# The rows of x for the dilation-16 tiles are requested by GpSimd's queue instead of SyncE's

## The chip, the cores and the metric

The kernel runs on the eight cores of one Trainium2 chip, the same program on each, with no traffic between them. Each core computes 256 of the 2048 tokens. The metric is device time in microseconds (us) of the slowest core; the time before is a median of 386.33 us over three runs (384.96 to 388.27).

## The reference, cut to what matters

One layer with two parallel mixers on x (2048 tokens by 1024 features):

```
h = x * (1 + scale(c)) + shift(c)
[q, k, v | z_attn | u_x, g_b, g_c, z_conv | g_A, g_B] = h W_in + b_in
branch A: causal windowed attention in three groups of 4 heads, dilation 1, 4 and 16; outputs mixed by their denominators
branch B: g_b * conv3(g_c * u_x) * silu(z_conv), projected
x <- LayerNorm(alpha * x + gate(c) * ((sigmoid(g_A) y_A + sigmoid(g_B) y_B) W_out + b_out))
```

In the group of dilation 16 a token attends to all earlier tokens of its residue mod 16, so every core needs x of the whole sequence for it.

## The kernel before, in words

All products of the projections are made in three parts: a weight tile is rounded by ACT to a high part (`w_hi`), and the rest (`w_lo`) is found by DVE or by GpSimd (called a split here, line L475); TensorE multiplies high by high (L615), then by the low part of h (L617), then low by high (L620). The order of TensorE's work is a list, `SEQ_PE`, written out by `plan()`. Its items have a kind and numbers: `ux`, `gc`, `gb` and so on are the projections ("fills"), and between them stand the pieces of attention. TensorE raises the semaphore `item_done` by one after each item. ACT, DVE and GpSimd run through the same list, each with its part of each item, and `splits_after(n)` says which splits of weights stand behind item n. SyncE's queue (SP) holds the DMA requests, sorted by the item that frees the target.

Keys and values of dilation 16 are not stored. Instead, for tile a of `G3_TILES` (0 to 7, two residues each), item S (`scores_of_far`, L718) multiplies the queries, already carried through the key weights, by the transposed rows of x (`x3t_in`); T turns the probabilities; V (`weigh_far`, L770) multiplies them by the rows of x themselves (`x3_in`); X turns that result back. `x3t_in` and `x3_in` lie in `flow` and hold two residues each, 2 x 512 KB, with no second copy: the rows for tile a+1 can be requested when S (for `x3t_in`) or V (for `x3_in`) of tile a is done, and S or V of tile a+1 waits for them to land. In the trace's names the DRAM tensors `x3_t` and `x3` appear as in_x_t and in_x. Two or three fills stand between S of one tile and S of the next.

Weight tiles come in pairs of 1 MB into `w_raw`, which has room for five pairs. Their requests stand in the same SP list:

```python
for pair in range(PAIR0 + AHEAD, NPAIR):
    jobs.append((freed_at(pair), 0, "weights", pair))
...
for frees, _, what, n in sorted(jobs):
```

GpSimd's part in this stretch is a loop over `SEQ_PE` with nothing but its splits: each waits for `hi_done` of its tile, i.e. for ACT.

Of the kernel before, what the change touches and what calls it, by code (L numbers as in the profile page):

```python
# [99 lines left out]
G3_TILES, G1_TILES, G2_TILES = range(0, 8), range(8, 16), range(16, 24)  # L100
# [69 lines left out]
SEQ_PE = plan()  # L170
POS = {(it.kind, it.a, it.b): n for n, it in enumerate(SEQ_PE)}
# [95 lines left out]
def splits_after(pos):  # L267
    return [s for s in range(len(SPLITS)) if SPLIT_AFTER[s] == pos]


def build(nc, w_all, w_ada_t, xt_ext, x3_t, x3, x_own, cols_h, consts_h, b_out, ln_g, ln_b, out):
# [4 lines left out]
    with ExitStack() as top:  # L276
        def sem(name):
            return top.enter_context(nc.semaphore(name))
# [38 lines left out]
        x3t_in = flow[:, 0:2 * D].rearrange("p (r k j) -> p r k j", r=2, k=KT)  # L317
        x3_in = flow[:, 2 * D:4 * D].rearrange("p (r d) -> p r d", r=2)
# [66 lines left out]
        item_done = sem("item_done")  # L385
# [9 lines left out]
        cols_in, consts_in = sem("cols_in"), sem("consts_in")  # L395
        x3t_sem = [sem(f"x3t_in{r}") for r in range(2)]
        x3_sem = [sem(f"x3_in{r}") for r in range(2)]
        acc_free = [sem(f"acc_free{b}") for b in range(NACC)]
        hi_done = sem("hi_done")
        lo_dve, lo_pool = sem("lo_dve"), sem("lo_pool")  # L400
# [71 lines left out]
        def split_lo(eng, tt_op, s, done):  # L472
            t = TILES[SPLITS[s]]
            eng.wait_ge(hi_done, s + 1)
            tt_op(raw_tile(t, w_lo), raw_tile(t, w_raw), hi_tile(t).bitcast(F32), ALU.subtract).then_inc(done, 1)  # L475
# [8 lines left out]
        def natural(a):  # L484
            return a.rearrange("p (i r) -> p r i", r=DIL2)

        def late(a, first):
            return a[:, 0:LATE].rearrange("p (r i) -> p r i", r=DIL2)[:, :, first:P]
# [14 lines left out]
        with nc.Block() as block:  # L503
            @block.sync
            def _(sp):

                jobs = []
                for pair in range(PAIR0 + AHEAD, NPAIR):
                    jobs.append((freed_at(pair), 0, "weights", pair))
                for r in range(DIL3):  # L510
                    jobs.append((POS["S", r // 2 - 1, 0] if r >= 2 else -1, 1, "x3t", r))
                    jobs.append((POS["V", r // 2 - 1, 0] if r >= 2 else POS["S", 1, 0], 2, "x3", r))
                for i in range(KT):
                    jobs.append((POS["zc", i - 2, 0] + 1 if i >= 2 else POS["V", G3_TILES.stop - 1, 0], 3, "gate_w", i))
                jobs.append((max(POS["V", NATT - 2, 0], POS["zc", KT - 1, 0] + 1), 3, "ln_rows", 0))
# [22 lines left out]
                for pair in range(PAIR0, PAIR0 + AHEAD):  # L538
# [3 lines left out]
                    if pair == PAIR0 + 1:  # L542
                        sp.dma_start(consts[:, P:NCONST], consts_h[:, P:NCONST]).then_inc(consts_in, 16)
                sp.wait_ge(summed, 2 * KT)
                for frees, _, what, n in sorted(jobs):
                    if what == "gate_w":
                        sp.wait_ge(item_done, frees + 1)
# [51 lines left out]
            @block.gpsimd  # L599
            def _(pool):  # L600
                nc.gpsimd.memset(kb_rows, 0.0).then_inc(rows_zeroed, 1)
                for k in range(KT):
                    pool.wait_ge(h_lo_done, k + 1)
                    nc.gpsimd.tensor_copy(natural(h_lo[:, k]), late(lr[:, k % X_ROOM], P - PART // DIL2)).then_inc(nat_lo, 1)  # L604
                for n in range(len(SEQ_PE)):
                    for s in splits_after(n):
                        if ON_POOL[s]:
                            split_lo(pool, nc.gpsimd.tensor_tensor, s, lo_pool)

            @block.tensor  # L610
            def _(pe):
# [95 lines left out]
                def scores_of_far(a):  # L707
                    if a >= 2:
                        pe.wait_ge(biased, a - 1)
                    to = score[:, a % 2]  # L710
                    if a == 0:
                        pe.wait_ge(qt_act, KT)
                        pe.wait_ge(qt_dve, KT)
                    for r in range(2):
                        pe.wait_ge(x3t_sem[r], 16 * (a + 1))
                    for k in range(KT):
                        for r in range(2):
                            mm = nc.tensor.matmul(to[r * HEAD:(r + 1) * HEAD, 0:J3], qx[:, k, 2 * a + r], x3t_in[:, r, k],  # L718
                                                  start=(k == 0), stop=(k == KT - 1), skip_group_check=True)
                    return mm  # L720
# [39 lines left out]
                def weigh_far(a):  # L760
                    pe.wait_ge(pt_ready, a + 1)
                    pt = prob_t[:, a % 2]
                    if a:
                        for half in range(2):
                            pe.wait_ge(px_staged[half], a)
                    for r in range(2):
                        pe.wait_ge(x3_sem[r], 16 * (a + 1))
                    for half in range(2):
                        for r in range(2):
                            mm = nc.tensor.matmul(outp[r * R3:(r + 1) * R3, half], pt[:, r * R3:(r + 1) * R3],  # L770
                                                  x3_in[:, r, half * 512:(half + 1) * 512], start=True, stop=True,
                                                  skip_group_check=True)
                    return mm
# [786 lines left out]
```

## Time and profile before

| | |
|---|---|
| median of three runs | 386.33 us |
| the profiled execution, slowest core | 386.88 us |
| its span on the slowest core (core 5) | 385.1 us |
| spans of the eight cores | 378.0 to 385.1 us |
| TensorE busy, of the span | 92% |
| VectorE / ScalarE / GpSimd busy | 66% / 55% / 16% |
| DMA moved | 84.68 MB, mean 220 GB/s |

All stretches below are in us from the start of the span of core 5. An engine's idle time matters only where TensorE, which is busy for nine tenths of the span, ends up waiting for it. The eight dilation-16 tiles lie between 92 and 205 us.

### The profile page before, as it was taken

The numbers are of one execution on the slowest core, as the hardware profiler recorded it, in microseconds if no ns is written. First come the engines' busy times: TensorE is split into PE (matmuls) and PEld (weight loads), VectorE is DVE, ScalarE is ACT, GpSimd is POOL, SyncE is SP. The second block draws the span as 40 slices with busy tenths as digits, with TensorE's granted clock in tenths as the row PEclk, the third lists the DMA queues.
The fourth block names the chain that finished last, engine by engine and source line by source line (L and its number), as shares of the span: only waits on it lengthen the run. The fifth ranks groups of instructions, "written<-read, shape, count | busy, mean of one in ns | idle before, by whom it ended". The sixth has DMA issues, their size and how long they took to land.

```text
span 385.1 us, 7280 instructions; the slowest of 8 cores (378.0 to 385.1 us)
## 1 busy us (share of the span) xinstructions
PE 354.9 (92%) x2843; PEld 318.7 (83%) x2843; DVE 254.8 (66%) x440; ACT 210.0 (55%) x357; POOL 62.0 (16%) x34
## 2 busy tenths in 40 slices
PE   7789989899979999999899999878999999999991
PEld 6688978788878878977678699768999999999880
DVE  4686767636842148574787646797854895867866
ACT  2466559749344354555566349765855765433711
POOL 0012213404122022041040202020211220000000
PEclk9899999999989999999999999968999999999998
DMA  8999999818999999994655386655784748745002
GB/s 206 328 321 335 329 302 335 279 29 244 255 264 259 294 306 265 277 310 161 214 160 167 111 248 245 217 171 148 230 226 172 247 183 230 277 148 192 2 0 109
DMA packets 23992, 84.68 MB, mean 220 GB/s; under 512 B 2276, under 2 KB 3220, under 8 KB 23832
## 3 DMA queue, kind: packets, MB, share of 16 engines
q1 hardware_dynamic: 23816, 84.17, 69.9%
q8 instruction: 23, 0.38, 0.4%
q14 instruction: 9, 0.07, 0.1%
q10 hardware_dynamic: 144, 0.07, 0.1%
HBM read 83.15 MB, written 1.08 MB: 219 GB/s over the span
## 4 chain that ended last, share of the span: by engine, by line
PE 60%; DMA 15%; DVE 11%; ACT 6%; issue 3%; SPq 3%; DVEq 0%; ACTq 0%
PE acc L615 13%; PE acc L617 12%; PE acc L620 12%; DMA w_raw<-in_w_all 9%; DMA flow<-in_x_t 6%; PE score L718 4%; PE score L944 3%; PE outp L770 2%; PE acc L896 2%; PE acc L883 1%; PE outp L944 1%; PE acc L667 1%; DVE flow L1198 1%; DVE xr L1175 1%; DVE wide L1354 1%
## 5 line engine op out<-in xcount | busy, mean ns | idle before, releaser
L475 DVE TENSOR_TENSOR w_lo<-w_raw,w_hi 128x1024 fp32r<-128x1024 f32 x63 | 82.6, 1321 | 49.9 <-ACT w_hi L966 49.3
L966 ACT CAST w_hi<-w_raw 128x1024 fp32r<-128x1024 f32 x83 | 85.8, 1047 | 47.6 <-DMA w_raw<-in_w_all 22.6
L475 POOL TENSOR_TENSOR w_lo<-w_raw,w_hi 128x1024 fp32r<-128x1024 f32 x21 | 51.5, 2455 | 201.9 <-ACT w_hi L966 201.9
L615 PE MATMUL acc<-h_hi,w_hi 128*128 128x256 f32 (+2 forms) x432 | 67.1, 300 | 0.0
L615 PEld LDWEIGHTS acc<-h_hi,w_hi 128*128 128x128 f32 x432 | 57.7, 196 | 9.3 <-issue 8.6
L617 PE MATMUL acc<-h_lo,w_hi 128*128 128x256 f32 (+2 forms) x432 | 62.9, 290 | 0.0
L620 PE MATMUL acc<-h_hi,w_lo 128*128 128x256 f32 (+2 forms) x432 | 61.4, 285 | 0.0
L617 PEld LDWEIGHTS acc<-h_lo,w_hi 128*128 128x128 f32 x432 | 57.9, 196 | 0.0
L620 PEld LDWEIGHTS acc<-h_hi,w_lo 128*128 128x128 f32 x432 | 56.6, 192 | 0.0
L972 ACT ACTIVATE prob<-prob,neg_m 128x128 f32<-128x128 f32 (+2 forms) x24 | 10.9, 456 | 44.8 <-DVE neg_m L1252 44.8
L718 PE MATMUL score<-flow,wide 128*64 128x128 f32 x256 | 16.8, 286 | 3.7 <-DMA flow<-in_x_t 3.7
L718 PEld LDWEIGHTS score<-flow,wide 128*64 128x64 f32 x256 | 14.8, 143 | 5.1 <-issue 5.0
L604 POOL CAST h_lo<-lr 128x384 fp32r<-128x384 f32 x8 | 10.0, 1255 | 49.6 <-DVE lr L1172 49.6
L1175 DVE SCALAR_TENSOR_TENSOR xr<-u,cols,xr 128x256 f32<-128x256 f32 x16 | 16.0, 1000 | 0.6
L1133 ACT ACTIVATE wide<-acc,cols 128x256 f32<-128x256 f32 x16 | 7.6, 474 | 16.1 <-PE acc L620 16.1
L770 PE MATMUL outp<-flow,prob_t 128*64 128x512 f32 x64 | 15.5, 605 | 0.0
L1198 DVE CUSTOM_DVE_ANT_0 flow<-flow,c_row,cols 128x1024 f32<-128x1024 f32 x10 | 14.6, 1456 | 0.9 <-DMA flow<-in_w_ada_t 0.9
L667 PE MATMUL acc<-cv_hi,w_hi 128*128 128x256 f32 x48 | 8.3, 314 | 6.2 <-ACT cv_hi L1013 6.2
L1354 DVE TENSOR_SCALAR wide<-acc,mod 128x128 f32<-128x128 f32 x32 | 10.9, 405 | 4.7 <-PE acc L883 4.7
L1172 DVE TENSOR_TENSOR lr<-xr,cv_hi 128x768 fp32r<-128x768 f32 (+1 forms) x16 | 13.2, 822 | 0.7 <-ACT cv_hi L1013 0.6
L667 PEld LDWEIGHTS acc<-cv_hi,w_hi 128*128 128x128 f32 x48 | 6.7, 205 | 7.8 <-ACT cv_hi L1013 4.7
L1098 ACT ACTIVATE wide<-acc,mod 128x128 f32<-128x128 f32 x32 | 12.0, 455 | 1.8 <-PE acc L883 1.7
(199 smaller groups left out, 586.2 us busy)
## 6 DMA issues: line engine op xcount, KB each, us to landing
w_raw<-in_w_all SPq DMA_DIRECT2D x40, 1024.0 KB, 7.3
flow<-in_x_t SPq DMA_DIRECT2D x16, 512.0 KB, 7.5
flow<-in_x SPq DMA_DIRECT2D x16, 512.0 KB, 6.8
wide<-in_w_ada_t SPq DMA_DIRECT2D x12, 512.0 KB, 14.1
flow<-in_w_ada_t SPq DMA_DIRECT2D x12, 512.0 KB, 6.2
w_raw<-in_w_all SPq DMA_DIRECT2D x8, 512.0 KB, 15.1
xr<-in_xt_ext SPq DMA_DIRECT2D x8, 384.0 KB, 13.0
wide<-in_x_own SPq DMA_DIRECT2D x1, 1024.0 KB, 10.7
```

The costliest lines, as they stand in the source:

```text
L475: tt_op(raw_tile(t, w_lo), raw_tile(t, w_raw), hi_tile(t).bitcast(F32), ALU.subtract).then_inc(done, 1)
L615: nc.tensor.matmul(to, w[0](k), x[0](k), start=(first and k == 0), stop=False, skip_group_check=True)
L617: nc.tensor.matmul(to, w[0](k), x[1](k), start=False, stop=False, skip_group_check=True)
L620: mm = nc.tensor.matmul(to, w[1](k), x[0](k), start=False, stop=(last and k == n - 1), skip_group_check=True)
L667: return nc.tensor.matmul(to, toks if u.values else w, w if u.values else toks, start=(first_of_bank and k == 0 and step == 0), stop=(k == ...
L718: mm = nc.tensor.matmul(to[r * HEAD:(r + 1) * HEAD, 0:J3], qx[:, k, 2 * a + r], x3t_in[:, r, k], start=(k == 0), stop=(k == KT - 1), skip_ ...
L770: mm = nc.tensor.matmul(outp[r * R3:(r + 1) * R3, half], pt[:, r * R3:(r + 1) * R3], x3_in[:, r, half * 512:(half + 1) * 512], start=True, ...
L944: mm = nc.tensor.matmul(y_ps[tt][half], toks, (hi, hi, lo)[step][:, half * 512:(half + 1) * 512], start=(k == 0 and step == 0), stop=(k == ...
L966: nc.scalar.copy(hi_tile(t), raw_tile(t, w_raw)).then_inc(hi_done, 1)
L1175: return nc.vector.scalar_tensor_tensor(out=o, in0=a, scalar=s, in1=b, op0=op0, op1=op1)
L1198: nc.vector.tensor_tensor_reduce(out=w, in0=w, in1=c_row[:], scale=1.0, scalar=b, op0=ALU.mult, op1=ALU.add, accum_out=to).then_inc(summed, 1)
L1354: nc.vector.tensor_scalar(px_rows(it.a, k), src[:, j * P:(j + 1) * P], mod[:, k:k + 1], mod[:, KT + k:KT + k + 1], ALU.mult, ALU.add).then ...
```

## The change

The requests of residues 2 to 15 leave SP's list and go to GpSimd's loop. After items S and V of tiles 0 to 6, GpSimd waits for the item and then issues the two requests of the next tile, ahead of the splits that stand behind that item. These 28 requests have four semaphores of their own (`x3t_next`, `x3_next`), since two queues may not count on one; TensorE waits on them from tile 1 on. The rows of tile 0 stay with SP.

```diff
@@ semaphores
+        x3t_next = [sem(f"x3t_next{r}") for r in range(2)]
+        x3_next = [sem(f"x3_next{r}") for r in range(2)]
@@ SP's list
                 for r in range(DIL3):
-                    jobs.append((POS["S", r // 2 - 1, 0] if r >= 2 else -1, 1, "x3t", r))
-                    jobs.append((POS["V", r // 2 - 1, 0] if r >= 2 else POS["S", 1, 0], 2, "x3", r))
+                    if r < 2:
+                        jobs.append((-1, 1, "x3t", r))
+                        jobs.append((POS["S", 1, 0], 2, "x3", r))
@@ GpSimd
-                for n in range(len(SEQ_PE)):
+                for n, it in enumerate(SEQ_PE):
+                    if it.kind in ("S", "V") and it.a in G3_TILES[:-1]:
+                        pool.wait_ge(item_done, n + 1)
+                        for r in range(2):
+                            if it.kind == "S":
+                                pool.dma_start(x3t_in[:, r], x3_t[2 * it.a + 2 + r]).then_inc(x3t_next[r], 16)
+                            else:
+                                pool.dma_start(x3_in[:, r], x3[2 * it.a + 2 + r]).then_inc(x3_next[r], 16)
                     for s in splits_after(n):
@@ scores_of_far
-                        pe.wait_ge(x3t_sem[r], 16 * (a + 1))
+                        pe.wait_ge(x3t_next[r], 16 * a) if a else pe.wait_ge(x3t_sem[r], 16)
@@ weigh_far
-                        pe.wait_ge(x3_sem[r], 16 * (a + 1))
+                        pe.wait_ge(x3_next[r], 16 * a) if a else pe.wait_ge(x3_sem[r], 16)
```

GpSimd's program before, from its first memset on; L475 is the split, and all 21 follow one another:

```order
L601 MEMSET bias 128x256
L604 COPY h_lo<-lr 128x4x96 [waits h_lo_done] x8
L475 ISA
L475 TENSOR_TENSOR w_lo<-w_raw,w_hi 128x1024 [waits hi_done] x21
L503 UNCONDITIONAL_BRANCH
```

The same queue now, from the splits on; L477 is the split, L613 requests transposed rows (behind items S), L615 plain ones (behind items V):

```order
L477 TENSOR_TENSOR w_lo<-w_raw,w_hi 128x1024 [waits hi_done] x5
L613 DMA flow<-in_x_t 128x1024 [waits item_done]
L613 DMA flow<-in_x_t 128x1024
L613 DMA flow<-in_x_t 128x1024 [waits item_done]
L613 DMA flow<-in_x_t 128x1024
L477 TENSOR_TENSOR w_lo<-w_raw,w_hi 128x1024 [waits hi_done]
L613 DMA flow<-in_x_t 128x1024 [waits item_done]
L613 DMA flow<-in_x_t 128x1024
L477 TENSOR_TENSOR w_lo<-w_raw,w_hi 128x1024 [waits hi_done]
L615 DMA flow<-in_x 128x1024 [waits item_done]
L615 DMA flow<-in_x 128x1024
```

The requests of tile 1 stand behind the fifth split, those behind S of tile 1 follow at once, and from there splits and requests alternate.

SP's queue before, from the weights that follow tile 0's rows; L522 requests a pair of weight tiles, L558 transposed rows, L560 plain ones:

```order
L522 DMA w_raw<-in_w_all 128x2x1024 [waits item_done] x5
L558 DMA flow<-in_x_t 128x1024 [waits item_done] x2
L522 DMA w_raw<-in_w_all 128x2x1024 [waits item_done]
L558 DMA flow<-in_x_t 128x1024 [waits item_done] x2
L560 DMA flow<-in_x 128x1024 [waits item_done] x2
L522 DMA w_raw<-in_w_all 128x2x1024 [waits item_done]
L558 DMA flow<-in_x_t 128x1024 [waits item_done] x2
L522 DMA w_raw<-in_w_all 128x2x1024 [waits item_done]
```

The same queue now, from tile 0's transposed rows on (L561 transposed rows, L525 weights, L563 plain rows, L553 weights of the gate):

```order
L561 DMA flow<-in_x_t 128x1024 [waits summed]
L561 DMA flow<-in_x_t 128x1024
L525 DMA w_raw<-in_w_all 128x2x1024 [waits item_done] x6
L563 DMA flow<-in_x 128x1024 [waits item_done] x2
L525 DMA w_raw<-in_w_all 128x2x1024 [waits item_done] x9
L553 DMA flow<-in_w_ada_t 128x1024 [waits item_done] x2
```

Only the plain rows of tile 0 still stand between the weights; in time they are requested when S of tile 1 is done.

## Rows read from the trace of the kernel before

**Rows 1.** The page, slowest core: busy us of each engine, share of the span, instructions.

```profile
PE 354.9 (92%) x2843; PEld 318.7 (83%) x2843; DVE 254.8 (66%) x440; ACT 210.0 (55%) x357; POOL 62.0 (16%) x34
```

**Rows 2.** Waits between 85 and 215 us, core 5: waiter, releaser, us, times, longest.

```profile
PE score L718 <- DMA flow<-in_x_t: 3.7, 3, 2.0
ACT w_hi L966 <- DMA w_raw<-in_w_all: 2.7, 1, 2.7
```

**Rows 3.** The same wait on core 0, the fastest.

```profile
PE score L718 <- DMA flow<-in_x_t: 0.4, 1, 0.4
```

**Rows 4.** TensorE in order of time, core 5: start, us, line, idle before and its releaser.

```profile
92.15 1.97 PE L718 MATMUL score<-flow,wide 128*64 128x128 f32 x32
...
100.93 1.97 PE L718 MATMUL score<-flow,wide 128*64 128x128 f32 x32 [0.88 <-DMA flow<-in_x_t]
...
110.89 3.00 PE L718 MATMUL score<-flow,wide 128*64 128x128 f32 x32 [1.98 <-DMA flow<-in_x_t]
...
129.41 1.94 PE L770 MATMUL outp<-flow,prob_t 128*64 128x512 f32 x8
...
170.21 1.97 PE L718 MATMUL score<-flow,wide 128*64 128x128 f32 x32 [0.84 <-DMA flow<-in_x_t]
```

**Rows 5.** SP's queue in order of time, core 5: start, us, request.

```profile
94.16 0.82 SPq L558 DMA_DIRECT2D flow<-in_x_t  x2
97.21 0.38 SPq L522 DMA_DIRECT2D w_raw<-in_w_all  x1
102.93 1.38 SPq L558 DMA_DIRECT2D flow<-in_x_t  x2
...
119.52 1.38 SPq L560 DMA_DIRECT2D flow<-in_x  x2
```

**Rows 6.** GpSimd in order of time, core 5; the last row is the page's group of its smallest operation.

```profile
92.29 5.81 POOL L475 TENSOR_TENSOR w_lo<-w_raw,w_hi 128x1024 fp32r<-128x1024 f32 x2 [15.08 <-ACT w_hi L966]
...
118.82 2.39 POOL L475 TENSOR_TENSOR w_lo<-w_raw,w_hi 128x1024 fp32r<-128x1024 f32 x1 [8.39 <-ACT w_hi L966]
...
L604 POOL CAST h_lo<-lr 128x384 fp32r<-128x384 f32 x8 | 10.0, 1255 | 49.6 <-DVE lr L1172 49.6
```

**Rows 7.** The first two of these splits on core 0.

```profile
91.69 5.82 POOL L475 TENSOR_TENSOR w_lo<-w_raw,w_hi 128x1024 fp32r<-128x1024 f32 x2 [15.09 <-ACT w_hi L966]
```

**Rows 8.** Requests of two transfers, start of each, and below it their us to landing.

```profile
L558 SPq DMA_DIRECT2D flow<-in_x_t x2: 341/390/439, 94.2 to 94.5; - x2
DMA to landing us min/median/max: 5.3/5.8/6.2
...
L560 SPq DMA_DIRECT2D flow<-in_x x2: 428/428/429, 104.4 to 104.8; - x2
DMA to landing us min/median/max: 8.2/8.9/9.6
...
L558 SPq DMA_DIRECT2D flow<-in_x_t x2: 328/378/429, 160.4 to 160.8; - x2
DMA to landing us min/median/max: 8.4/8.9/9.3
```

**Rows 9.** The same for plain rows: second request behind V of tile 0, both behind V of 5.

```profile
L560 SPq DMA_DIRECT2D flow<-in_x x1: 1011/1011/1011, 119.9 to 119.9; - x1
DMA to landing us min/median/max: 9.3/9.3/9.3
...
L560 SPq DMA_DIRECT2D flow<-in_x x2: 327/378/429, 177.2 to 177.6; - x2
DMA to landing us min/median/max: 4.5/4.9/5.4
```

**Rows 10.** Stretches of core 5: us, PE, PEld, DVE, ACT, POOL busy, granted clock, DMA share, GB/s.

```profile
92.00:104.00 12.00, 11.12 (x123) 10.46 (x123) 9.51 (x14) 7.49 (x11) 5.81 (x2) 1.00 0.88 250
...
112.00:124.00 12.00, 12.00 (x95) 9.96 (x94) 3.48 (x9) 3.88 (x10) 2.39 (x1) 0.87 0.97 258
...
172.00:184.00 12.00, 12.00 (x92) 9.85 (x89) 5.92 (x10) 5.41 (x12) 2.46 (x2) 1.00 0.59 194
```

## The prediction, made before the run

> **What bounds the kernel now.** I read the page first: TensorE is busy for 354.9 us of the span [rows 1], so only what makes TensorE wait can move the time by much. The second view is the list of waits for the stretch of the dilation-16 tiles. On the slowest core TensorE waits there three times for transposed rows of x, 3.7 us in all [rows 2]; on core 0 once, 0.4 us [rows 3]. The third is TensorE in order of time, which puts these waits ahead of S of tiles 1, 2 and 7: 0.88, 1.98 and 0.84 us [rows 4]. So the whole prize on the core that sets the time is 3.7 us, plus what the clock took: after the wait of 1.98 us the granted clock (between its levels of 1.2 and 2.4 GHz) was 0.87 of the full one in the stretch from 112 to 124 us, 0.13 x 12 = 1.6 us of TensorE's time, while the stretch with the wait of 0.88 us stands at 1.00 [rows 10]. Together 5.3 us.
>
> Why are the rows late? SP's queue in order of time answers whether the request is late. S of tile 0 ends at 92.15 + 1.97 = 94.12 and SP's request starts at 94.16; S of tile 1 ends at 102.90 and the request starts at 102.93 [rows 4, 5]. SP is on time to 0.04 us; nothing that is queued there holds these requests. The lateness lies behind the request: the second transfer of tile 1 lands 6.2 us after its request, that of tile 7 9.3 us, and where the DMA engines are slack, behind V of tile 5, 5.4 us [rows 8, 9]; their busy share was 0.97 in one of the full stretches and 0.59 in the slack one [rows 10]. The rows of x share one queue with the weights, and the wait is for bytes.
>
> **What the change removes.** SP loses 28 requests of 0.33 to 0.43 us for most, up to 1.0 [rows 5, 8, 9]. Since SP was waiting ahead of each of these, that is worth nothing on the path. The weight requests behind them wait for later items anyway; ACT's one wait for weights here, 2.7 us [rows 2], reaches TensorE in none of the rows of its waits, so earlier weights are worth nothing either.
>
> **What it adds on GpSimd.** The four semaphores cost nothing, and the waits of S and V are one for one. The order matters: the requests of tile 1 stand behind the fifth split. GpSimd's fourth and fifth splits run from 92.29 to 98.10 [rows 6], right across the end of S of tile 0 at 94.12. On core 0 it is the same, 91.69 to 97.51 [rows 7], so this is no accident of one core. The requests of tile 1 therefore start at 98.10 instead of 94.16, 3.9 us later. The queued splits themselves can bear their new waits: GpSimd is idle for 15.08 and 8.39 us ahead of those in these rows [rows 6], and TensorE waits for GpSimd nowhere in the list. If that cover were gone, each pair of requests would push a split by its own length, about 2 us.
>
> What one request costs GpSimd no row shows. From below it is SP's 0.4 us; from above a split of that moment, 5.81 / 2 = 2.9 us. I take 1.0, nearest to GpSimd's smallest operation, the cast of 1.26 us [rows 6], and a little under it since no data pass through. No row excludes less than SP's price, but a gain on SP's own time of 0.04 us could not be seen.
>
> **Term 1, S of tile 1.** The first request starts at 98.1, the second 1.0 later; it takes 0.6 longer than SP's and lands 5.4 us on, as in the slack stretch: 98.1 + 1.0 + 0.6 + 5.4 = 105.1. TensorE began S at 100.93, so +4.2 us. From below, with SP's 0.4: 98.1 + 0.4 + 5.4 = 103.9, +3.0. From above, with 2.9 and the 6.2 us of this very place (a pair of weight tiles is requested at 97.21 [rows 5]): 98.1 + 2.9 + 2.5 + 6.2 = 109.7, +8.8.
>
> **Term 2, the clock after it.** A wait of about 5 us is longer than the 1.98 us that was followed by a clock of 0.87, so S of tile 1 now pays the 1.6 us too (0 to 1.6).
>
> **Term 3, S of tile 2.** GpSimd is free here, so its requests start with the end of S. In SP's queue the plain rows of tile 0 stood behind them, requested at 104.4 and 104.8 [rows 8]; now they start at the same moment in the other queue. If they cost nothing, the second transfer lands 1.0 + 0.6 + 5.4 = 7.0 us after S of tile 1, while TensorE's fills last 110.89 - 1.98 - 102.90 = 6.0: a wait of 1.0 in place of 1.98, -1.0. If both megabytes land together, that is where the last of them landed before, 104.8 + 9.6 = 114.4, or 11.5 us after S: a wait of 5.5, +3.5. I take the middle, +1.2.
>
> **Term 4, later tiles.** The second transfer of V of tile 1 landed at 119.9 + 9.3 = 129.2, and V started at 129.41: 0.2 us to spare [rows 4, 9]. Its request now waits for the split until 118.82 + 2.39 = 121.21 instead of 119.52, +1.7, and the two requests are 1.2 us longer: 2.7 us late if the queue gives nothing back. S of tile 7 has nothing to spare and would lose 1.2. Against this, requests beside the weights may land sooner: 9.3 us against 5.4 in a slack queue. From -0.8 (the wait of tile 7 goes) to +3.9 (2.7 + 1.2); I take +1.1, below the middle, since a TensorE that waited for tile 1 leaves the DMA engines time to catch up.
>
> **Sum.** 4.2 + 1.6 + 1.2 + 1.1 = +8.1 us. TensorE takes its items in a fixed order and the fills behind are the same, so I let all of it reach the end. The profiled execution took 386.88 us, 0.55 above the median of the three runs: 395.0 against it, 394.5 against the median, which I forecast.
>
> **Rival 1: the queue of its own lets the rows overtake (not slower).** The weights no longer stand ahead of them. Then tile 1 still pays 3.0 + 1.6, but the waits of tiles 2 and 7 and the clock after tile 2 go, 1.98 + 1.6 + 0.84: +0.2 us, 386.5 against the median. For it speaks the gap between 9.3 and 5.4 us; against it, that the largest wait, at tile 2, had plain rows of x behind it in the queue, which it now meets as competitors. It decides from the point where the second transfer of tile 2 lands within 6.0 us of the end of S of tile 1. In the Trainium skill, DMA: Bandwidth & Descriptors, section Queues, rings and completion order, each DMA engine goes round between the queues that have work, packet by packet. By that rule rows and weights would share evenly, and it works for this rival at tile 7 and against it at tile 2; no run here shows two loaded queues yet. Where in addition GpSimd takes requests up while a split still runs, so that the first term is gone with its wait, the kernel gains all 5.3 us: 381.
>
> **Rival 2: a request is dear on GpSimd (slower by far).** With 2.9 us for each, as for a split under VectorE's traffic, all terms stand at their upper ends: 8.8 + 1.6 + 3.5 + 3.9 = 17.8, about 404. VectorE is busy for 9.51 of the 12 us from 92 to 104 [rows 10], which speaks for it; that the requests carry no tensor data speaks against. In the Trainium skill, SBUF — State Buffer, section SBUF: two separate sides, descriptors of a request from GpSimd can't be written while VectorE holds the port the two share, and the request stands until it lets go. No row here shows such a request.
>
> **Rival 3: the change does not do what it says.** Each request as soon as its item is done is what SP already did, to 0.04 us. If GpSimd were no later and the queues alike, the time would stay at 386; the splits at 92.29 to 98.10 are the reason against it.
>
> **How the numbers follow.** A run of this kernel can tell about 1% (3.9 us) from no change. The forecast has 0.62, nearly all of it slower by over 1%, since tile 1 alone brings 3.0 + 1.6 at the least if the clock falls. Rival 1 has 0.18 at 386.5 and 0.05 at 381, rival 2 0.12, rival 3 0.03. Slower: 0.12 + 0.60 = 0.72; same: 0.18 + 0.03 + 0.02 = 0.23; faster 0.05. The range reaches down to rival 1 and up to rival 2, 386 to 404; the two tails hold about 2 in 10.
>
> **What would show it.** On GpSimd, requests that start at the end of the fifth split, near 98, not near 94. On TensorE, a wait ahead of S of tile 1 of 4 us or more (0.88 before) and a clock below 1 behind it. At S of tile 2, a wait of 1 to 5.5 us. Later, a wait ahead of V of tile 1 that was not there. I am wrong if the second transfer of tile 1 lands before 102, or if transfers from GpSimd land clearly faster than SP's did, so that the waits of tiles 2 and 7 vanish; and low, if tiles 3 to 7 wait a microsecond or more each.

## The result, and the profile after

The changed kernel takes 399.77 us, the kernel before 385.21 us (medians of eight runs each). The ratio of the runs that compare is 1.0352, 95% interval 1.0314 to 1.0389: 13.6 us slower (0.0352 x 385.2). The forecast was 8.1 us slower, with a range up to 404.

In some executions, whatever the kernel, some cores show a mean granted clock of about 0.90 or below and the time is some per cent longer; the ratios leave such executions out (three of the eight here, the profiled one of 414.91 us with its cores 6 and 7 among them), and traces are read on the other cores alone. The list of cores, kernel after (span, granted clock):

```profile
core 0: 395.2 us, clock 0.961
core 1: 400.9 us, clock 0.957
core 2: 386.7 us, clock 0.972
core 3: 391.5 us, clock 0.966
core 4: 386.0 us, clock 0.967
core 5: 394.0 us, clock 0.959
```

Before, the eight cores lay between 378.0 and 385.1 us. Now these six lie between 386.0 and 400.9: the spread has doubled, and the slowest core is the time.

The prediction was worked out on core 5, so core 5 first: TensorE in order of time, kernel after (start, duration, engine, line, operation, in brackets the wait ahead). L728 is S, L780 is V; the rows are S of tiles 0, 1 and 2, V of tile 0 and S of tile 7.

```profile
92.72 1.97 PE L728 MATMUL score<-flow,wide 128*64 128x128 f32 x32
...
107.86 3.68 PE L728 MATMUL score<-flow,wide 128*64 128x128 f32 x32 [7.27 <-DMA flow<-in_x_t]
...
122.28 2.96 PE L728 MATMUL score<-flow,wide 128*64 128x128 f32 x32 [4.11 <-DMA flow<-in_x_t]
128.91 1.94 PE L780 MATMUL outp<-flow,prob_t 128*64 128x512 f32 x8
...
180.59 1.97 PE L728 MATMUL score<-flow,wide 128*64 128x128 f32 x32
```

Against [rows 4], S of tile 0 starts 0.57 us later, S of tile 1 6.93 and S of tile 2 11.39. Nothing is lost after that: S of tile 7 starts 10.38 later, its old wait of 0.84 is gone, and the span ends 8.9 later (394.0 against 385.1). On this core the loss sits at S of tiles 1 and 2 alone. The list of waits of core 5 from 85 to 215 us has both in one row (us in total, times, longest), where [rows 2] had 3.7 us in three:

```profile
PE score L728 <- DMA flow<-in_x_t: 11.4, 2, 7.3
```

The same row of core 0, which had 0.4 us [rows 3]:

```profile
PE score L728 <- DMA flow<-in_x_t: 11.7, 2, 7.3
```

GpSimd in order of time, core 5, after (L613 requests transposed rows, L615 plain ones):

```profile
92.85 5.81 POOL L477 TENSOR_TENSOR w_lo<-w_raw,w_hi 128x1024 fp32r<-128x1024 f32 x2 [15.07 <-ACT w_hi L976]
98.60 1.23 POOL L613 DMA_DIRECT2D flow<-in_x_t  x2
111.85 1.04 POOL L613 DMA_DIRECT2D flow<-in_x_t  x2 [12.02 <-PE score L728]
```

S of tile 0 ends at 92.72 + 1.97 = 94.69. The request that follows it starts at 98.60, when the fifth split is done, and not at 94.7. Each request takes GpSimd about 0.6 us. SP's queue, core 5, after:

```profile
89.77 8.37 SPq L525 DMA_DIRECT2D w_raw<-in_w_all  x2
111.58 1.95 SPq L563 DMA_DIRECT2D flow<-in_x  x2
```

The second of these weight requests ends at 98.14. Before, the pair was requested at 97.21, behind tile 1's rows at 94.16 [rows 5]; now its request is done half a microsecond before theirs starts. What the queues moved shows the price (core 5, after, from 100 to 102, then 102 to 104, then 104 to 106 us; packets, MB, share of 16 engines; q1 is SP's queue, q0 GpSimd's):

```profile
q1 hardware_dynamic: 157, 0.64, 97.3%
...
q1 hardware_dynamic: 95, 0.34, 70.5%
q0 software_dynamic: 34, 0.14, 37.8%
...
q0 software_dynamic: 189, 0.72, 90.0%
q1 hardware_dynamic: 6, 0.00, 2.8%
```

For more than three microseconds after the request GpSimd's queue moves nothing while SP's moves the weights. The second transfer lands at 107.7, 8.4 us after its request, and TensorE waits until 107.86. At tile 2 it is the same with the plain rows: requested by SP at 111.58 and by GpSimd at 111.85, but from 113 to 115 only SP's queue moves bytes, although the engines have room (46.7%), and from 115 to 117 both:

```profile
q1 hardware_dynamic: 73, 0.30, 46.7%
...
q0 software_dynamic: 112, 0.44, 87.2%
q1 hardware_dynamic: 71, 0.23, 28.0%
```

The granted clock goes with the waits (core 5, after, answers to [rows 10]: stretch, length, busy time of PE, PEld, DVE, ACT, POOL with instructions, granted clock, DMA share, GB/s):

```profile
92.00:104.00 12.00, 8.60 (x87) 8.09 (x85) 9.51 (x13) 8.05 (x11) 6.98 (x4) 0.94 0.62 183
104.00:112.00 8.00, 4.13 (x34) 3.83 (x35) 2.36 (x6) 0.00 (x0) 0.15 (x1) 0.50 0.30 116
112.00:124.00 12.00, 7.89 (x73) 7.71 (x73) 3.85 (x8) 3.52 (x7) 3.27 (x3) 0.93 0.75 261
```

From 104 to 112 TensorE stands half idle at the lower of its two levels (0.50 is 1.2 of 2.4 GHz), with the DMA engines busy for 0.30 of the time. S of tile 1 takes 3.68 us in place of 1.97.

### The profile page after: what moved, and what is told of

It is laid out like the page before. It is cut to its first block, busy times and chain, and to the rows that moved or that the text cites. A ratio compares the mean times of both kernels' runs of the same rounds, so it can differ in the third digit from the quotient of the medians.

```text
span 413.1 us, 7280 instructions; the slowest of 8 cores (386.0 to 413.1 us)
## 1 busy us (share of the span) xinstructions
PE 375.3 (91%) x2843; PEld 334.3 (81%) x2843; DVE 256.4 (62%) x440; ACT 210.7 (51%) x357; POOL 75.8 (18%) x62
## 4 chain that ended last, share of the span: by engine, by line
PE 67%; DMA 14%; DVE 7%; ACT 5%; SPq 3%; issue 2%; POOL 2%; DVEq 0%; ACTq 0%
PE acc L625 14%; PE acc L627 13%; PE acc L630 13%; DMA w_raw<-in_w_all 8%; DMA flow<-in_x_t 5%; PE score L728 5%; PE outp L780 4%; PE score L954 3%; PE acc L893 2%; PE acc L906 2%; POOL w_lo L477 1%; PE outp L954 1%; PE acc L677 1%; PE acc L662 1%; SPq L537 1%
## 5 line engine op out<-in xcount | busy, mean ns | idle before, releaser
L477 DVE TENSOR_TENSOR w_lo<-w_raw,w_hi 128x1024 fp32r<-128x1024 f32 x63 | 82.6, 1320 | 52.1 <-ACT w_hi L976 51.5
L477 POOL TENSOR_TENSOR w_lo<-w_raw,w_hi 128x1024 fp32r<-128x1024 f32 x21 | 51.3, 2444 | 157.3 <-ACT w_hi L976 157.3
L625 PE MATMUL acc<-h_hi,w_hi 128*128 128x256 f32 (+2 forms) x432 | 69.8, 308 | 0.0
L625 PEld LDWEIGHTS acc<-h_hi,w_hi 128*128 128x128 f32 x432 | 60.4, 208 | 10.8 <-issue 10.1
L627 PE MATMUL acc<-h_lo,w_hi 128*128 128x256 f32 (+2 forms) x432 | 65.3, 297 | 0.0
L630 PE MATMUL acc<-h_hi,w_lo 128*128 128x256 f32 (+2 forms) x432 | 64.3, 294 | 0.0
L627 PEld LDWEIGHTS acc<-h_lo,w_hi 128*128 128x128 f32 x432 | 60.5, 207 | 0.0
L630 PEld LDWEIGHTS acc<-h_hi,w_lo 128*128 128x128 f32 x432 | 59.5, 204 | 0.0
L728 PE MATMUL score<-flow,wide 128*64 128x128 f32 x256 | 20.9, 333 | 14.9 <-DMA flow<-in_x_t 14.9
L728 PEld LDWEIGHTS score<-flow,wide 128*64 128x64 f32 x256 | 18.6, 171 | 16.4 <-issue 16.3
L780 PE MATMUL outp<-flow,prob_t 128*64 128x512 f32 x64 | 18.7, 711 | 0.0
L613 POOL DMA_DIRECT2D flow<-in_x_t x14 | 7.7, 549 | 33.1 <-PE score L728 33.0
```

The costliest lines, as they stand in the source:

```text
L625: nc.tensor.matmul(to, w[0](k), x[0](k), start=(first and k == 0), stop=False, skip_group_check=True)
L627: nc.tensor.matmul(to, w[0](k), x[1](k), start=False, stop=False, skip_group_check=True)
L630: mm = nc.tensor.matmul(to, w[1](k), x[0](k), start=False, stop=(last and k == n - 1), skip_group_check=True)
```

## The experiments

**Theory 1** (from the prediction's steps, as the result left them): the loss is made at tiles 1 and 2, by the splits ahead of tile 1's requests and by plain rows and weights that move in the other queue at the same moment. **Theory 2**: GpSimd's way of making a request or its transfers are dearer everywhere, so that any request moved there costs. Further rivals are told with the runs. Times over the kernel before are the ratio times some 384.5 us.

**e1: only the plain rows by GpSimd.** The transposed rows go back into SP's list.

```diff
+                    jobs.append((POS["S", r // 2 - 1, 0] if r >= 2 else -1, 1, "x3t", r))
-                    if it.kind in ("S", "V") and it.a in G3_TILES[:-1]:
+                    if it.kind == "V" and it.a in G3_TILES[:-1]:
```

> Only the plain rows (behind V) are requested by GpSimd, the transposed ones by SP as before. Theory 1 (the loss is the place of the transposed requests of tiles 1 and 2: behind the fifth split, then beside other transfers): no loss, 384 to 388 us, S of tile 1 waits about 1 us and S of tile 2 about 2 us as in the kernel before. Theory 2 (every request through GpSimd is late by itself, so the loss is spread): about half of the 14 us, 390 to 393 us, with waits ahead of V.

385.35 against 384.78 us, 1.0025 (0.9993 to 1.0057): no change that can be told. The step at V of tile 1 is real, though. Core 3 of this run, GpSimd and then TensorE at that place:

```profile
117.29 2.39 POOL L477 TENSOR_TENSOR w_lo<-w_raw,w_hi 128x1024 fp32r<-128x1024 f32 x1 [7.55 <-ACT w_hi L976]
119.63 1.23 POOL L615 DMA_DIRECT2D flow<-in_x  x2
...
127.89 1.94 PE L780 MATMUL outp<-flow,prob_t 128*64 128x512 f32 x8 [1.50 <-DMA flow<-in_x]
```

The request stands behind a split and V waits 1.50 us; seven of the eight cores wait 0.5 to 1.7 there. Whether this costs a microsecond of the end or is given back, the interval does not tell. Theory 2 is out for half of the requests.

**e2: only the transposed rows by GpSimd.**

```diff
-                    if it.kind in ("S", "V") and it.a in G3_TILES[:-1]:
+                    if it.kind == "S" and it.a in G3_TILES[:-1]:
```

> Only the transposed rows (behind S) are requested by GpSimd, the plain ones by SP. Theory 1: the whole loss, 397 to 401 us, a wait of 6 to 7.5 us ahead of S of tile 1 and 1.5 to 4.5 us ahead of S of tile 2. Theory 2: the other half, 391 to 394 us.

A single time compares, 397.72 against 384.78 us, so there is no interval. S of tile 1 waits 5.2 to 7.6 us on all cores, S of tile 2 0.6 to 6.0. As far as one time tells, the 12.9 us are nearly the whole loss, so it lies with the transposed rows.

**e3: the requests ahead of the splits.** GpSimd's fourth and fifth splits are issued behind tile 1's requests, all else as in the changed kernel.

```diff
-                    for s in splits_after(n):
+                    first_s = POS["S", 0, 0]
+                    if n == first_s:
+                        mine = [s for m in range(POS["qt", KT - 1, 1], n + 1) for s in splits_after(m)]
+                    else:
+                        mine = [] if POS["qt", KT - 1, 1] <= n < first_s else splits_after(n)
+                    for s in mine:
```

> As the changed kernel, but GpSimd's fourth and fifth split stand behind the requests of tile 1, so these start at the end of S of tile 0 (near 94 us instead of 98). Theory 1: S of tile 1 waits 2.5 to 4 us less (3 to 4 us are left from the slower start and the sharing), the time falls to 390 to 394 us. Theory 2 (the split is not what holds it): S of tile 1 still waits 6 us or more, 398 to 400 us.

1.0186 (1.0151 to 1.0221), 7.2 us over the kernel before: the order on GpSimd's queue is worth 13.6 - 7.2 = 6.4 us. Core 0 of this run, GpSimd and TensorE:

```profile
93.68 1.23 POOL L613 DMA_DIRECT2D flow<-in_x_t  x2 [17.20 <-PE score L733]
94.92 4.74 POOL L477 TENSOR_TENSOR w_lo<-w_raw,w_hi 128x1024 fp32r<-128x1024 f32 x2
...
101.79 1.97 PE L733 MATMUL score<-flow,wide 128*64 128x128 f32 x32 [2.51 <-DMA flow<-in_x_t]
...
115.07 3.42 PE L733 MATMUL score<-flow,wide 128*64 128x128 f32 x32 [5.30 <-DMA flow<-in_x_t]
```

The requests now start with the end of S of tile 0, and the wait of tile 1 shrinks to 0.4 to 2.8 us on the eight cores, below the 3 to 4 that were expected to be left. Tile 2 still waits 2.6 to 6.3: a second cause.

**e4: tile 1's transposed rows by SP again.**

```diff
+                    if r < 4:
+                        jobs.append((POS["S", 0, 0] if r >= 2 else -1, 1, "x3t", r))
-                    if it.kind in ("S", "V") and it.a in G3_TILES[:-1]:
+                    if it.kind in ("S", "V") and it.a in G3_TILES[:-1] and (it.kind, it.a) != ("S", 0):
```

> As the changed kernel, but the transposed rows of tile 1 are requested by SP, as before. Theory 1: the wait ahead of S of tile 1 is about 1 us again, that of tile 2 is 1 to 4 us (tile 2 still meets the plain rows of tile 0 and a pair of weights in the other queue), the time 386 to 391 us. Theory 2: only one of 14 pairs is cured, 396 to 399 us.

1.0125 (1.0089 to 1.016), 4.8 us over. Tile 1 waits at most 1.1 us, as before the change; tile 2 waits 1.5 to 7.0, more than the 1 to 4 expected. Core 5 of this run shows tile 2 cleanest, since GpSimd is free. SP, GpSimd, TensorE:

```profile
101.44 0.80 SPq L564 DMA_DIRECT2D flow<-in_x  x2
...
101.72 1.23 POOL L614 DMA_DIRECT2D flow<-in_x_t  x2 [4.16 <-PE score L729]
...
113.47 3.68 PE L729 MATMUL score<-flow,wide 128*64 128x128 f32 x32 [6.04 <-DMA flow<-in_x_t]
```

Two requests of a megabyte each, 0.28 us apart, and the queues of that core from 105 to 106 and from 107 to 108:

```profile
q1 hardware_dynamic: 105, 0.36, 101.6%
...
q0 software_dynamic: 53, 0.22, 82.8%
q1 hardware_dynamic: 39, 0.10, 32.2%
```

SP's queue has the DMA engines to itself until 107, and GpSimd's first bytes move 5 us after their request. The engines are not full all that time: from 102 to 103 SP's queue takes 28.6% of them and GpSimd's nothing. The plain rows are needed only by V of tile 0, which starts 6.6 us behind S of tile 2 (122.28 and 128.91 on core 5 of the changed kernel). On core 0 of the same run GpSimd's bytes start 2.7 us after the request and S waits 1.54. SP, GpSimd and VectorE there:

```profile
100.61 2.38 SPq L564 DMA_DIRECT2D flow<-in_x  x2
...
100.89 1.23 POOL L614 DMA_DIRECT2D flow<-in_x_t  x2 [4.16 <-PE score L729]
...
101.24 1.23 DVE L477 TENSOR_TENSOR w_lo<-w_raw,w_hi 128x1024 fp32r<-128x1024 f32 x1
```

VectorE starts its split 0.35 us behind GpSimd's request on core 0 and 0.33 behind it on core 5 (102.05 and 101.72), with the same operations after it, so it is not VectorE's work that makes 2.7 us into 5. In the changed kernel, core 5, VectorE is idle from 112.8 us and GpSimd's bytes still start only at 115.4. What differs in e4 is SP's pair of requests, spread over 2.38 us on core 0 and done in 0.80 on core 5. That does not decide it either: in the changed kernel it is the other way round (done in 0.82 us on core 0, where the bytes start 2.3 us after the request, and in 1.95 on core 5, where they start after 3.6). What sets the length of this delay stays open.

**e5 and e7: plain rows of tile 0 requested early,** in the changed kernel (e5) and in the kernel before (e7). Their buffer is free from the start.

```diff
-                        jobs.append((POS["S", 1, 0], 2, "x3", r))
+                        jobs.append((-1, 2, "x3", r))
```

> As the changed kernel, but the plain rows of tile 0 are requested with its transposed ones, some 45 us earlier, so that tile 2's transposed rows no longer meet them. Theory 1 (at tile 2 the loss is the plain rows that go into SP's queue at the same moment): S of tile 1 still waits 5 to 7.5 us, S of tile 2 no more than 1.5 us on any core; 391 to 395 us. Theory 2 (GpSimd's requests are slow there whatever stands beside them, for instance since VectorE is busy): S of tile 2 still waits 1.5 to 6 us, 397 to 400 us.

> The kernel before, all requests by SP, with the plain rows of tile 0 early. If the wait of 1.98 us ahead of S of tile 2 comes from bytes ahead of its rows, it stays, since the plain rows stood behind them in SP's queue: 383 to 387 us, no change that can be told. If the plain rows slowed them as a neighbour, the wait goes: 381 to 384 us.

e5 came out at 407.45 us instead of the expected 391 to 395, but none of its times compares with the others, so the time is left open and only waits are read, on cores 0, 1, 6 and 7. S of tile 1 waits 5.9 to 7.7 us, S of tile 2 not at all except on core 1 (TensorE, e5):

```profile
107.82 3.68 PE L728 MATMUL score<-flow,wide 128*64 128x128 f32 x32 [7.74 <-DMA flow<-in_x_t]
...
118.68 1.97 PE L728 MATMUL score<-flow,wide 128*64 128x128 f32 x32 [0.89 <-DMA flow<-in_x_t]
```

Without plain rows beside it tile 2's wait goes. How GpSimd's requests fare alone shows on core 0 of e5, with no packet of any queue between 108.6 and 109.7 us (GpSimd in order of time, then the median us from these requests to landing):

```profile
108.58 1.04 POOL L613 DMA_DIRECT2D flow<-in_x_t  x2 [10.63 <-PE score L728]
...
flow<-in_x_t POOLq DMA_DIRECT2D x2, 512.0 KB, 3.9
```

Their first bytes move 1.2 us after the request and the rows land after 3.9; on core 5 of the changed kernel, beside the plain rows, it was 3.6 and 8.8. e7 took 383.79 against 384.28 us, 0.9991 (0.9972 to 1.001): where one queue holds both in order, the early request buys nothing.

**e6: e3 and e5 together.**

> Both mendings: tile 1's requests ahead of the fourth and fifth split, and the plain rows of tile 0 early. Theory 1: only the slower start of a GpSimd request is left, S of tile 1 waits 0.4 to 2.8 us as with the first mending alone, S of tile 2 at most 1.5 us; 384 to 388 us. Theory 2: the wait ahead of S of tile 2 stays, 390 to 393 us.

387.64 against 384.28 us, 1.0093 (1.0059 to 1.0127), 3.6 us over and 3.6 below e3. Tile 1 waits 0 to 2.2 us, tile 2 at most 1.1. Undoing the two causes takes 10 of the 13.6 us away while GpSimd still makes all 28 requests, so Theory 1 holds for these 10. The remaining 3.6 us are not taken apart by any run. With TensorE on time again, its trace has small waits further on: 0.4 to 2.7 us ahead of S of tile 3 or 4 on six cores, 0.4 to 1.2 ahead of V of tile 1 on four.

**e8: the hold alone.** The kernel before, SP issuing everything, but its first request for tile 1 waits until GpSimd's fifth split is done.

```diff
+                    if what == "x3t" and n == 2:
+                        sp.wait_ge(lo_pool, lo_count(POOL_BEFORE_S0, True))
```

> The kernel before, all requests by SP, but the first request of tile 1 also waits for GpSimd's fifth split, as it has to on GpSimd's queue. It prices the late start alone, on the old queue. Theory 1: the request starts 4 us late, S of tile 1 waits 4 to 5 us, the clock falls behind it, S of tile 2 waits about 2 us; 389 to 392 us, two or three fifths of the whole loss. Theory 2 (the queue, not the place): 385 to 387 us.

1.0163 (1.0125 to 1.0201), 6.3 us over, the same size as the 6.4 that e3 takes away. S of tile 1 waits 2.9 to 5.2 us on the eight cores. Core 1, SP and TensorE:

```profile
97.22 0.81 SPq L561 DMA_DIRECT2D flow<-in_x_t  x2
...
104.21 3.68 PE L721 MATMUL score<-flow,wide 128*64 128x128 f32 x32 [5.13 <-DMA flow<-in_x_t]
```

So the wait for the split costs as much on SP's queue. Here the second transfer lands within 7 us of its request; GpSimd's took over 8 on core 5 of the changed kernel.

**e9 and e11: tiles 1 and 2 by SP, the other 24 requests by GpSimd** (e11 with the plain rows of tile 0 early as well).

```diff
+                    if r < 6:
+                        jobs.append((POS["S", r // 2 - 1, 0] if r >= 2 else -1, 1, "x3t", r))
-                    if it.kind in ("S", "V") and it.a in G3_TILES[:-1]:
+                    if it.kind in ("S", "V") and it.a in G3_TILES[:-1] and (it.kind, it.a) not in (("S", 0), ("S", 1)):
```

> As the changed kernel, but the transposed rows of tiles 1 and 2 are requested by SP in their old places; all 24 other requests stay with GpSimd. Theory 1 (the loss lies at these two places alone): waits ahead of S of tiles 1 and 2 of at most 2 us, 383 to 387 us. Theory 2 (a cost on every request): 390 us or more.

> Tiles 1 and 2 by SP as in the run beside it, and the plain rows of tile 0 early as well: the version that should beat both kernels if GpSimd's queue brings the later tiles' rows sooner. Theory 1: the waits of tiles 1 and 2 are those of the kernel before, at most 2 us, that of tile 7 (0.84 us) is gone: 382 to 385 us, between no change and 0.5% faster. Theory 2: 390 us or more.

e9: 386.36 against 384.46 us, 1.0044 (1.001 to 1.0078). e11: 385.2, 1.0017 (0.999 to 1.0044). Twenty-four of 28 requests may go to GpSimd for 1.7 us or nothing. In e9 S of tile 2 waits up to 2.3 us, a little over the 2 expected. No version beats the kernel before. Core 5's old wait at tile 7 is gone in the changed kernel, but core 1 waits 0.86 us there, and core 5 of e11 0.67: no run shows that GpSimd's queue ends it.

**e10: a second queue that is not GpSimd's.** The kernel before, tile 2's transposed rows alone on ScalarE's queue.

```diff
+                    if before and before.kind == "S" and before.a == 1:
+                        act.wait_ge(item_done, n)
+                        for r in range(2):
+                            act.dma_start(x3t_in[:, r], x3_t[4 + r]).then_inc(x3t_act[r], 16)
```

> The kernel before, with the transposed rows of tile 2 alone on the queue of ScalarE, which makes its descriptors in hardware as SP's does. If at tile 2 it is the second queue beside SP's plain rows that costs, S of tile 2 waits 3 to 6 us as with GpSimd's queue there, 388 to 392 us. If it is GpSimd's way of making a request, the wait is 1 to 2.5 us, 384 to 386 us.

388.98 us, 1.0117 (1.0092 to 1.0142), 4.5 us over for two requests out of 28. S of tile 2 waits 2.6 to 6.0 us. Core 4, TensorE, and its queues from 108 to 110 (q10 is ScalarE's):

```profile
112.81 3.68 PE L720 MATMUL score<-flow,wide 128*64 128x128 f32 x32 [5.02 <-DMA flow<-in_x_t]
```

```profile
q10 hardware_dynamic: 103, 0.38, 51.7%
q1 hardware_dynamic: 77, 0.28, 43.8%
```

ScalarE's request starts at 101.81, with the end of S of tile 1, and its first bytes move 2.6 us later, so a late start is not GpSimd's alone. Then the two queues share the engines about evenly, and the urgent megabyte ends when the other one does: its second transfer lands at 112.7, SP's at 112.9. A second queue beside SP's is enough for tile 2's loss; it need not be GpSimd's. In the Trainium skill, DMA: Bandwidth & Descriptors, section Queues, rings and completion order, a DMA engine goes round between queues with work, packet by packet. These rows agree (103 and 77 packets). In the rows of e4 above GpSimd's queue got nothing until 107 us, also while the engines had room; whether its packets were not there yet or were not taken, no row decides.

**The sum,** built up from the kernel before: e9 +1.7 us; with tile 2's requests on GpSimd as well (e4) +3.1 more; with tile 1's too, ahead of the splits (e3), +2.4; behind them (the changed kernel) +6.4. Together 13.6. Each of these steps is the difference of two ratios with intervals of some 1.3 us to either side, so it is known to about 2 us.

## Why the prediction was right or wrong

The sign and the two places were right and the size was not: +8.1 us forecast, +13.6 measured. By its steps:

- **Term 1, S of tile 1 (+4.2).** The mechanism is shown by e3 and e8. The size was not: on core 5 the wait grew from 0.88 to 7.27 us, so +6.4, inside the bounds of 3.0 and 8.8. The request itself was cheaper than assumed (0.6 against 1.0 us); what was missed is the landing. I gave it 5.4 us from a slack stretch, and the median was 8.2, with the weight pair now ahead and GpSimd's bytes starting over 3 us after the request.
- **Term 2, the clock (+1.6).** Right: 3.68 - 1.97 = 1.7 us.
- **Term 3, S of tile 2 (+1.2, a wait of 3.2 in place of 1.98).** The cause was right, shown by e5, e6 and e10. Core 5 waits 4.11 us, inside the bounds of 1.0 to 5.5 and above the middle that I took: +2.1.
- **Term 4, later tiles (+1.1).** Wrong in sign on core 5. Tiles 3 to 7 wait for nothing there, and 2.5 us are given back from S of tile 2 to the end (11.39 to 8.9). The wait at V of tile 1 that I priced shows in e1, e6 and e9 (0.2 to 2.0 us), where TensorE comes to it on time.
- **The sum was made on one core.** On core 5 the span grew by 8.9 us, near to the forecast partly by luck, since the misses of terms 1 and 3 and of term 4 cancel. But core 5 had a wait of 1.98 us and the lower clock at tile 2 already. Cores 0 and 1 had 0.4 and 0.5 us of waits for transposed rows in the whole stretch, and in their traces of before S of tile 2 took 1.97 us; now core 0 waits 4.31 us there and pays the clock a second time. TensorE, core 0, S of tile 2 before, then S of tiles 1 and 2 after:

```profile
107.76 1.97 PE L718 MATMUL score<-flow,wide 128*64 128x128 f32 x32 [0.39 <-DMA flow<-in_x_t]
...
107.92 3.68 PE L728 MATMUL score<-flow,wide 128*64 128x128 f32 x32 [7.35 <-DMA flow<-in_x_t]
121.96 3.56 PE L728 MATMUL score<-flow,wide 128*64 128x128 f32 x32 [4.31 <-DMA flow<-in_x_t]
```

Core 0's span grew by 17.2 us (378.0 to 395.2), core 1's by 19.8 (381.1 to 400.9), core 2's by 3.6. Core 2 waits 1.37 us at tile 2. TensorE, core 2, after:

```profile
105.86 3.35 PE L728 MATMUL score<-flow,wide 128*64 128x128 f32 x32 [6.31 <-DMA flow<-in_x_t]
116.60 1.97 PE L728 MATMUL score<-flow,wide 128*64 128x128 f32 x32 [1.37 <-DMA flow<-in_x_t]
```

In the five executions that the ratio uses, the 40 spans of cores lie between 383.9 and 398.1 us, median 392.1, and which cores are long changes from one to the next. Of the two traces that have both causes, the changed kernel's and e2's, the slowest core read has both waits in full: core 1 here (7.57 and 4.27 us), core 3 there (6.79 and 5.97). For the executions without a trace that is argued and not shown. So the failed step, beside the sizes, is letting the core that was slowest before stand for the time.

Of the rivals: on core 5 the wait of tile 7 went (rival 1), though core 1 now has one there; but at tile 2 the second transfer landed far later than the 6.0 us from which that rival decides. Rival 2 fell: the two requests at 98.60 took 1.23 us together, with VectorE busy for 9.51 of the 12 us from 92 to 104. In the Trainium skill, SBUF — State Buffer, section SBUF: two separate sides, descriptors from GpSimd stand while VectorE holds their common port. The traces here show neither a request of the 2.9 us that I had put on it nor, on the two cores of e4, a delay of the bytes that goes with VectorE. Rival 3 is refuted by the request at 98.60.

## What to carry to other kernels

A transfer that shares a queue with others has its place in an order: ahead of what is needed later. Given a queue of its own it lost that place here, and in e10 it landed when its neighbour did; ask for the less urgent transfer earlier instead (e6). On a compute engine's queue a request also waits for the work ahead of it, even when nothing else depends on that work's time. And where the time is that of the slowest of eight cores, price a new wait on the cores that have none yet.

## What the runs showed of the hardware

GpSimd's issue of a request is cheap (about 0.6 us, SP's 0.4), and alone its first bytes moved 1.2 us after it (e5, core 0); where SP's queue was loaded they moved 2.7 and 5.3 us after it (e4, cores 0 and 5). Behind V of tile 5, in a slack stretch, all its rows had landed 3.6 to 4.3 us after their requests on core 0 of the changed kernel. SP's queue and ScalarE's shared the engines at 103 to 77 packets (e10). And behind the waits of 5 us and more that are shown here, the following S took 1.4 to 1.7 us longer, at the lower clock; behind shorter waits it came out either way (1.97 us after a wait of 3.35 on core 4 of e3, 3.50 after 2.02 at tile 3 on core 5 of e9).
